# Half of the final scores computed in the stage that turns the keys, on four of eight cores

### What is the reference?

```python
# shared side, once, from the residual stream x after the first layer
kv_a = rmsnorm(x, norm_kv) @ w_dkv                 # 1024 x (256 + 64)
ckv  = rmsnorm(kv_a[..., :256], norm_ckv)          # latent keys and values
kpe  = rope(kv_a[..., 256:], pos)                  # rotary keys
# queries of the last layer, 8 heads; the key up-projection is absorbed into q
score = (q_lat @ ckv.T + rope(q_rope) @ kpe.T) * MLA_SCALE     # scale folded into q
p = softmax(where(mask, score, -inf))
o = (p @ ckv) @ w_uv                               # then gate, w_out_b, residual, rmsnorm
```

### What was edited?

All eight PSUM banks of the role are now one tensor `banks`, held by `Lead` and cut by both blocks, so that what one block writes can be read by the next. The scores of the first 512 keys, for both groups of four heads, are computed in `last_tile()` (`first_scores`) into banks 0 and 2, where the final block keeps them; its own loop computes only the second 512 keys. The second bank for key turns moves from `sc[:, 0]` to `sc[:, 2]`. The turns with p = 3 and p = 4 run inside the last latent product, after its third and sixth chunk; the other engines' orders follow, and GpSimd prepares six rotary keys ahead of the last latent factor instead of four.

```diff
-                key_banks = pj[:, 1, :], sc[:, 0, :]
+                key_banks = pj[:, 1, :], sc[:, 2, :]
...
+            def first_scores(u):
+
+                out = lead.banks[:, 2 * u, :]
+                for k in range(2):
+                    q = [half[:, k, 4 * u:4 * u + 4, :].rearrange("p h n -> p (h n)") for half in lead.ql]
+                    pe.matmul(out, q[0], lead.ckvT[0][:, k, 0:512], start=k == 0, stop=False)
+                    pe.matmul(out, q[0], lead.ckvT[1][:, k, 0:512], start=False, stop=False)
+                    pe.matmul(out, q[1], lead.ckvT[0][:, k, 0:512], start=False, stop=False)
+                q = lead.qr[:, 4 * u:4 * u + 4, :].rearrange("p h n -> p (h n)")
+                pe.matmul(out, q, lead.kr[:, 0, 0:512], start=False, stop=False)
+                pe.matmul(out, q, lead.kr[:, 1, 0:512], start=False, stop=True)
+
             def last_tile():
 
                 gates(1, range(0, 4))
                 turn_keys(0)
                 turn_keys(1)
                 turn_keys(2)
-                latent(N - 1)
+                latent(N - 1, range(0, 3))
+                turn_keys(3)
+                latent(N - 1, range(3, 6))
+                turn_keys(4)
+                latent(N - 1, range(6, KC))
                 gates(1, range(4, KC))
-                for p in range(3, N):
-                    turn_keys(p)
+                turn_keys(5)
+                pe.wait_ge(kt_lo, 5)
+                pe.wait_ge(lat_lo, 1)
+                first_scores(0)
+                turn_keys(6)
+                first_scores(1)
+                turn_keys(7)
```

On VectorE; ScalarE alike with `square_latent`, and its Tanh for the gate comes before p = 6 instead of p = 5, VectorE's gate product before p = 7 instead of p = 6:

```diff
-                for p in range(3):
+                for p in range(5):
                     keep_keys(p)
                 finish_latent(N - 1)
-                for p in range(3, N):
+                for p in range(5, N):
```

On GpSimd:

```diff
-                    for p in range(4):
+                    for p in range(6):
                         double_key(p)
                 latent_factor(N - 1)
                 if lead:
-                    for p in range(4, N):
+                    for p in range(6, N):
                         double_key(p)
```

In the final block's `scores(u)`:

```diff
-                for b in range(2):
+                for b in range(1, 2):
                     out, at = sc[:, 2 * u + b, :], slice(b * 512, (b + 1) * 512)
```

More of the change, by code:

```diff
@@ L198, with __init__ @@
     SLOTS = 12
-    def __init__(self, role, near, far, layer):
+    def __init__(self, nc, role, near, far, layer):
         words = len(role.tiles) * P
         self.uv = near(layer, "uv", [P, 2, D])
+        self.banks = layer.enter_context(nc.psum_tensor(role.named("banks"), [P, 8, 512], F32))
         with ExitStack() as first:
@@ L294, in layer_a_heads @@
         c1, c2, c3 = (sb(f"a_c{j}", [P, 1]) for j in range(3))
[L296 to L299, removed]
+        if lead:
+            pj, sc, tr, ops = lead.banks[:, 0:2, :], lead.banks[:, 2:6, :], lead.banks[:, 6, :], lead.banks[:, 7, :]
+        else:
+            pj, sc = ps("a_pj", [P, 2, 512]), ps("a_sc", [P, 4, 512])
+            tr, ops = ps("a_tr", [P, 512])[:], ps("a_o", [P, 512])[:]
         o_ps = ops[:, 0:P]
@@ L376, in turn_bank @@
         def turn_bank(n):
-            return pj[:, 0, :] if n < 4 else (tr[:], sc[:, 2, :], sc[:, 3, :])[(n - 4) % 3]
+            return pj[:, 0, :] if n < 4 else (tr, sc[:, 2, :], sc[:, 3, :])[(n - 4) % 3]
         BLOCKS = ([("cq", k) for k in range(KC)] + [("rope", k) for k in range(3)] + [("nope", n) for n in range(6)]
@@ L766, in out, with latent @@
                     last.then_inc(y_done, 1)
[L768 to L774, removed]
+            def latent(p, part=range(KC)):
+                if part[0] == 0:
+                    pe.wait_ge(t_lo, at[("x", p, 1)] + 1)
+                    if p == 0:
+                        pe.wait_ge(og_ready, STEPS)
+                    else:
+                        pe.wait_ge(ckv_ready, p)
+                for k in part:
                     if p == 0:
@@ L779, in latent @@
                                    (late.dkv[0][:, k, :], late.dkv[1][:, k, :]), k == 0, k == KC - 1)
-                last.then_inc(dk_done, 1)
+                if k == KC - 1:
+                    last.then_inc(dk_done, 1)
             def own_part(q):
@@ L1060, in last_tile @@
                 hi("x", N - 1, 1)
-                for p in range(3):
+                for p in range(5):
                     keep_keys(p)
                 square_latent(N - 1)
-                for p in range(3, N):
-                    if p == 5:
+                for p in range(5, N):
+                    if p == 6:
                         act.wait_ge(own_used, len(BLOCKS))
@@ L1308, in last_tile @@
                 lo("x", N - 1, 1)
-                for p in range(3):
+                for p in range(5):
                     keep_keys(p)
                 finish_latent(N - 1)
-                for p in range(3, N):
-                    if p == 6:
+                for p in range(5, N):
+                    if p == 7:
                         dve.wait_ge(g_tanh, 1)
@@ L3027, in own_attention @@
         ssq, ms, rms = sb("ssq", [P, 1]), sb("ms", [P, 1]), sb("rms", [P, 1])
[L3028 to L3031, removed]
+        sc, tr, lps, ops = lead.banks[:, 0:4, :], lead.banks[:, 4:6, :], lead.banks[:, 6, :], lead.banks[:, 7, :]
         y, o_ps, total = sc[:, 0, 0:KVL], sc[:, 1, 0:2 * P], ops[:, 2 * P:2 * P + 1]
@@ L3277, in build @@
                 latents = latent_store[:, 0:N * KVL].rearrange("p (t n) -> p t n", n=KVL), kpe
-            lead = Lead(role, near, far, layer) if role.shared else None
+            lead = Lead(nc, role, near, far, layer) if role.shared else None
             asked = ExitStack()
```

### What did one profiled run look like?

How to read it: one execution, slowest core, us unless ns; L and a number is a source line. 1 busy time by engine, 2 the same in 40 slices (tenths; PEclk the granted TensorE clock), 3 DMA queues, 4 the chain that set the end, 5 groups by cost and what they waited for, 6 DMA issues and landing times. The chain is left out here.

```text
span 778.4 us, 12726 instructions; the slowest of 8 cores (627.6 to 778.4 us)
## 1 busy us (share of the span) xinstructions
PE 726.7 (93%) x4082; PEld 602.5 (77%) x4082; DVE 472.5 (61%) x1187; ACT 416.8 (54%) x1225; POOL 260.8 (33%) x547
## 2 busy tenths in 40 slices
PE   2698999999999999999999999999979699999986
PEld 1477888888888888888888888888868588888864
DVE  2587867776776777677677767767764533333321
ACT  3577655665665566566556656655663422222331
POOL 0254434443443443344344334434422011111220
PEclk9899999999999999999999999999999799999999
DMA  5854111111111111111111111112224743552520
GB/s 147 258 158 138 41 34 52 35 42 42 45 41 35 51 35 42 38 48 41 35 52 35 42 37 49 41 35 58 83 69 131 222 158 88 176 193 72 212 82 8
DMA packets 53931, 62.26 MB, mean 80 GB/s; under 512 B 6112, under 2 KB 35168, under 8 KB 53856
## 3 DMA queue, kind: packets, MB, share of 16 engines
q1 hardware_dynamic: 53472, 60.77, 26.0%
q10 hardware_dynamic: 384, 0.59, 0.3%
HBM read 55.28 MB, written 6.06 MB: 79 GB/s over the span
## 5 line engine op out<-in xcount | busy, mean ns | idle before, releaser
L111 PE MATMUL core_a_pj<-core_wide_h,core_a_store 128*128 128x512 f32 x512 | 215.0, 420 | 15.5 <-DVE core_wide_l L1204 13.7
L113 PE MATMUL core_a_pj<-core_wide_h,core_a_store 128*128 128x512 f32 x512 | 204.1, 399 | 0.0
L112 PE MATMUL core_a_pj<-core_wide_l,core_a_store 128*128 128x512 f32 x512 | 203.3, 397 | 0.0
L1130 ACT ACTIVATE core_a_p<-core_a_sc,core_a_nmax 128x256 f32<-128x256 f32 (+7 forms) x128 | 94.8, 741 | 72.5 <-DVE core_a_nmax L1389 69.0
L111 PEld LDWEIGHTS core_a_pj<-core_wide_h,core_a_store 128*128 128x128 f32 x512 | 97.8, 191 | 34.3 <-DVE core_a_store L1214 16.1
L113 PEld LDWEIGHTS core_a_pj<-core_wide_h,core_a_store 128*128 128x128 f32 x512 | 97.2, 190 | 23.2
L112 PEld LDWEIGHTS core_a_pj<-core_wide_l,core_a_store 128*128 128x128 f32 x512 | 98.1, 192 | 17.3
L1496 POOL TENSOR_TENSOR core_a_roped<-core_a_xcos,core_a_xsin 128x128 f32<-128x128 f32 x128 | 82.6, 664 | 71.7 <-DVE core_a_xsin L1438 71.7
L1116 ACT ACTIVATE core_a_aT<-core_a_tr 128x512 f32<-128x512 f32 (+2 forms) x96 | 47.2, 492 | 107.6 <-PE core_a_tr L710 107.5
L1389 DVE TENSOR_REDUCE core_a_nmax<-core_a_sc 128x1 f32<-128x256 f32 (+7 forms) x128 | 97.0, 758 | 4.4
L1504 POOL TENSOR_SCALAR core_a_c<-core_a_ssq,core_a_rinv 128x1 f32<-128x1 f32 x64 | 23.1, 361 | 167.8 <-ACT x_first L1137 167.8
(11 more groups left out here) (203 smaller groups left out, 1258.5 us busy)
## 6 DMA issues: line engine op xcount, KB each, us to landing
raw<-in_w_in_a SPq DMA_DIRECT2D x62, 256.0 KB, 2.8
core_uv<-in_x SPq DMA_DIRECT2D x8, 512.0 KB, 7.3
scratch_o<-core_a_og SPq DMA_DIRECT2D x64, 64.0 KB, 1.5
raw<-in_w_out_a SPq DMA_DIRECT2D x16, 256.0 KB, 3.4
core_uv<-scratch_o SPq DMA_DIRECT2D x8, 512.0 KB, 6.2
core_a_p<-in_x SPq DMA_DIRECT2D x8, 512.0 KB, 4.6
core_own_ring<-in_w_b SPq DMA_DIRECT2D x16, 256.0 KB, 6.0
core_w_out_b<-in_w_out_b SPq DMA_DIRECT2D x2, 2048.0 KB, 13.2
```

What stands on the lines that cost most here:

```text
L111: pe.matmul(out, stat[0], mov[0], start=first, stop=False)
L112: pe.matmul(out, stat[0], mov[1], start=False, stop=False)
L113: return pe.matmul(out, stat[1], mov[0], start=False, stop=last)
L1130: act.activation(dst.rearrange("p (b n) -> p b n", b=len(ch)), sc[:, ch[0][0]:ch[0][0] + len(ch), 0:ch[0][2]], ACT.Exp, bias=nmax[:, mp:mp ...
```

### How fast was the old version?

| | before |
|---|---|
| median of 3 runs | 781.56 us (777.99 to 847.84) |
| the profiled execution | 780.51 us |
| span of its slowest core (core 5) | 778.4 us |
| spans of cores 4 to 7 | 775.9, 778.4, 777.4, 773.5 us |
| spans of cores 0 to 3 | 627.6, 669.2, 767.7, 767.7 us |
| core 5: TensorE busy | 726.7 us (93%) |
| VectorE, ScalarE, GpSimd busy | 61%, 54%, 33% |
| TensorE busy in 741.5 to 748.1 us | 3.29 of 6.60 us |
| TensorE busy in 748.1 to 756.0 us | 7.87 of 7.90 us |
| TensorE busy in 756.0 to 779.0 us | 15.59 of 23.00 us |

### What was expected?

The slowest core's own TensorE sequence (last latent product, key turns, final block's scores) was taken as the bound. Adding 1.1 us and removing 2.9 gave -1.8 us from 781.56, so 779.5 us, between 776.5 and 783 us.

### Did it help?

About level: a run takes 0.45% less time than it did.

The kernel with the change takes 777.53 us (median of 31 runs) and the kernel before 781.18 us (31 runs); the ratio is 0.9955, 95% interval 0.9945 to 0.9966, so 3.5 us less, between 2.7 and 4.3. The forecast was 779.5 us, 1.7 us under this 781.18 and 2.1 us under the 781.56 us known when it was made.

A forecast was written before the change was run, and what follows sets the result against it.

The forecast's parts named there:

- Moving the scores costs about 1.1 us among the key turns.: Key turns: 16 moved score matmuls, about 3.7 us, fill 2.6 us of waits, so the last turn begins about 1.1 us later.
- The block shortens by 2.9 us, not 3.7, since the exponential is no longer covered.: Final block: 3.7 us of scores leave, about 0.8 us of new TensorE wait for the first heads' maximum and exponential appears.
- The slowest core gains what one core's path gains.: Last latent product to final block: the slowest core ends on its own TensorE sequence, whose changes sum to -1.8 us.
- The way to the slower side.: Key turns: normalisation and key copies run later behind two extra turns; moved scores fill almost nothing, 3.7 added, 2.9 back, 783 us.

### Why was the prediction right in direction and half too small?

The main cause of the measured 3.5 us is a shorter path on cores 4 to 7: 39.68 us from the first key turn to the last matmul before, 37.79 after, 1.9 us less. Halving the final block's scores takes 2.9 us out of it and the moved matmuls put 1.06 us back into the key turns. The forecast's sum, 1.8 us less, is this path. The further 1.6 us are a term that it did not have; falls of TensorE's clock on some cores before explain part of them.

**Moving the scores costs about 1.1 us among the key turns.** It said that a turn without waits takes 0.38 us, that four turns took 4.47 us, and that 2.6 us of those waits could take the 3.7 us of moved work. The size held: the last turn came 1.06 us later. The reason did not. With the scores moved alone, the last turn came 3.4 us later and the path was 0.4 us longer than before; with the turns moved alone, it came 1.0 us earlier, measured at a clock of 0.81. So the moved scores, 3.9 us of matmuls here, add about 2 us and not 1.1, and the turns give 1 us back. The prediction said that these two turns only change place and gave them no value; in fact they and the keys prepared earlier are what empties the way to the last turns, and without them the change would have gained nothing on the path. That the 1.1 us came out is luck: the two misses cancel. The sum hid this, since it took the waits as one stock that the scores fill wherever they stand.

**The block shortens by 2.9 us, not 3.7, since the exponential is no longer covered.** It was 26.11 us before and 23.18 after, 2.93 us less. The mechanism held. The new wait for the exponential is 0.57 us where 0.8 was said, and the scores that left freed 3.5 us where 3.7 was said.

**The slowest core gains what one core's path gains.** This is the step that failed. The forecast took its rows from core 5, a core without a disturbance, and its sum stands for that of the slowest core. On core 4 of the same trace, and on one of two cores in a later trace of the same kernel, the granted clock fell from 2.4 to 1.2 GHz in the last key turns, about 1 us behind a stretch of 2 us in which TensorE was busy for 1.16 and 1.19 us, and stayed there for almost 7 us, into the final block's scores; these cores took 41.90 and 41.95 us for the 39.7 us of path. None of the twelve cores that came into this stretch at full clock with matmuls added to the waits shows it (four with the change, two with only the scores moved, two with scores moved and computed again, four with unused matmuls); of the eight with the waits left as before, two do. These counts are small. The records of all launches point the same way without traces: a mean clock of 0.982 or less on 37 of 107 cores before and on 20 of 124 after. The time is that of the slowest core, and such a core was the slowest in 14 of the 19 counted launches of before whose cores are on record, and in 8 of 29 after.

That filling the waits lowers the risk, and not the shorter path, is supported by two kernels that take nothing away. With unused matmuls in the waits of the kernel before, the path stayed at 39.7 us, and none of 14 cores had a mean clock of 0.982 or less. With the scores moved and computed again in the block, the path was 1.0 us longer than before, one core in 34 had such a clock, and the mean span was 774.3 us against 774.6. It is no guarantee. Of the cores that came in at 0.81, which no count above has, three fell to 0.50: two of four with the two turns moved alone, and one of two with the scores moved alone, the latter among its moved scores. Of the four such cores with the waits as before none fell, and neither did the two with the scores moved and computed again.

How much of the 1.6 us this accounts for is an estimate from the recorded launches. The mean core gained 774.6 - 772.1 = 2.5 us, plus or minus 0.8, so 0.6 us beyond the path; a fall costs 2.2 to 2.3 us on a core, and the share of cores at 0.982 or less went down from 35% to 16%, which makes about 0.4 us. For the slowest core it is more: taking 2.3 us off each such core shortens the slowest of four by 1.5 us on the mean of the 19 launches before, and by 0.5 us on the 29 after, so the falls that went are worth about 0.9 us. That makes 2.8 us with the path. The slowest of cores 4 to 7 went from 777.7 to 775.2 us on the mean of these launches, 2.5 us less. The 3.5 us have an interval from 2.7 to 4.3, so no further cause is needed, but none is excluded: an effect of the new banks ahead of the key turns could still be 1 us by the 8 spans of the kernel that has only the new banks.

The Trainium skill ("TensorE: Matmul & The Clock Gate", "Part 1: The HAM clock gate") states that the array runs at 1.2 or 2.4 GHz by how busy it has been lately; core 4 of the kernel before agrees, with 1.00, then 0.50, then 1.00 again. Other cores show one more level that lasts, 0.81, through whole stretches of dense matmuls. The section also states that the observation runs freely and does not start with the kernel, by which the same program could fall on one core and not on its neighbour; no run here shows why core 4 fell and core 7, with the same waits, did not.

**The way to the slower side.** It was that the moved scores would stand behind late copies and fill almost nothing, at 783 us, because of the two turns inside the latent product. The waits exist, but in the kernel without those turns: with the scores moved alone TensorE waits 0.44 us for the copies of turn 4, behind 1.08 us for GpSimd. The two turns prevented it, instead of causing it as the forecast feared.

### What carries over to other kernels?

Matmuls moved into waits are paid only with what the waits don't hold, but a wait is usable only where the moved work's own inputs are ready: here the work that feeds it had to be started earlier first. When work is taken from in front of another engine's chain, count what it was hiding. And read every core that can set the end, not only the slowest one: a stretch in which TensorE waits often can cost a clock fall on some cores, and then filling it can gain more than the path says. The slowest core is often one that fell, so the mean granted clock of every core is worth reading beside its span.

### What was not expected of the hardware?

- A fall of the clock came without a single long pause: the idle times of TensorE in the turns ahead of it were 1.08 and 0.49 us on core 4 of the kernel before. Most of its price was paid later, in dense work: from the first score to the turn of the probabilities 9.53 us instead of 7.77, against 0.45 us ahead of the scores.
- With the same waits one core fell and its neighbours did not. With only the scores moved, a core that was busy for 1.12 and 1.31 us of two stretches of 2 us kept the full clock.
- Cores that stood at 0.81 could fall to 0.50 too, with the two turns moved alone and with the scores moved alone; from the first score to the turn of the probabilities such cores took 11.12 and 10.02 us instead of 8.79 with the turns moved alone.
- Unused matmuls in existing waits left the path at 39.7 us and went with a higher mean clock, 0.9864 against 0.9840.
- The spans of counted cores go with their mean clock: before, the 37 cores at 0.982 or less took 777.6 us on the mean, and the 70 above it 773.1. These 4.5 us are twice the price of the fall in the key turns, so part of them has another source, which stays open.
